# The input projection of a recurrent mixer layer, regrouped into seven products per pair of chunks

### What is the reference?

```python
mod = (c @ w_ada[l] + b_ada[l])[:, None, :]
sh1, sc1, g1, sh2, sc2, g2 = jnp.split(mod, 6, axis=-1)
h = rmsnorm(x, norm_pre_mix[l]) * (1 + sc1) + sh1
y, st1 = mixer(h, ...)                       # begins with the lines below
x = x + g1 * rmsnorm(y, norm_post_mix[l])
h = rmsnorm(x, norm_pre_ffn[l]) * (1 + sc2) + sh2
f = jnp.square(jax.nn.relu(h @ w_ff1[l])) @ w_ff2[l]
x = x + g2 * rmsnorm(f, norm_post_ffn[l])

# in mixer: 1024 -> 4120 columns
z = (h @ w_in + b_in).astype(F32)
mq, mk, mv, mo, mi, mf, gqkv, gg, gb, ga, hq, hf, hi, hg = split_cols(z)
xc = jnp.concatenate([buf0.astype(F32), gqkv], axis=1)
conv = jax.nn.silu(sum(cw[j] * xc[:, j:j + L] for j in range(CONV_W)))   # 4 taps
gq = l2norm(heads(gq, G_HEADS)) * HEAD_DIM ** -0.5
gk = l2norm(heads(gk, G_HEADS))
lf = jnp.logaddexp(jnp.log(lb), jnp.log1p(-lb) + jax.nn.log_sigmoid(hf))
# mo, gg, hg become output gates: sigmoid or silu
```

### Which lines change?

The prologue no longer makes `hi` and `lo`: it writes the first 704 tokens of h as four blocks into SBUF and the others to memory, with ACT doing half of every second tile's modulation. The projection is 3 groups of 704 tokens by 17 units; a unit is a pair of chunks (the first pairs the gate chunk with itself), done as seven products of four slices, 352 tokens and three matmuls. DVE makes sums of weights (first group) and differences of x, takes the low parts of weights and x, and adds up the seven results; convolutions, norms and gates are done for a pair and 704 tokens one to three units later, with the last columns carried to the next group. GpSimd issues the stores of z. Two smaller parts: the gate stage starts two of its eight `w_ada` loads ahead of a wait and finishes the modulation in two halves; and the last four units of the feed-forward add their results in SBUF to sums loaded before, with the final residual on GpSimd. The core of the diff:

```diff
-ADA_REST = [8, 9, 6, 7, 4, 5, 10, 11]
+ADA_REST = [8, 9, 10, 11, 6, 7, 4, 5]
+ADA_SECOND = [8, 9, 6, 7]
...
+W11, W12, W21, W22, WS1, WS2, WS4 = range(7)
+WS3 = W21
+X11, X12, X21, X22, XT1, XT2, XT4 = range(7)
+XT3 = X12
+W_OF = (W11, WS2, WS1, WS3, W12, WS4, W22)
+X_OF = (X11, XT2, XT1, XT3, X21, X22, XT4)
+W_PARTS = {0: (0, 0), 3: (1, 0), 4: (0, 1), 6: (1, 1)}
+X_QUARTERS = ((X12, 0, 1), (X11, 0, 0), (X22, 1, 1), (X21, 1, 0))
+DIFFERENCES = ((XT1, X12, X11), (XT3, X22, X12), (XT2, X22, XT1), (XT4, X21, XT2))
...
+            def modulate(t):
+                act.wait_ge(turned, t + 1)
+                act.wait_ge(placed, NC)
+                if t >= FIRST + HB:
+                    act.wait_ge(h_out[t % HB], 16 * len(range(FIRST + (t - FIRST) % HB, t, HB)))
+                for k in range(KT // 2, KT):
+                    for to, cols in places(t, k):
+                        ins = act.activation(to, pt[:, t % 2, k, cols], ACT.Identity, scale=keep["A1"][:, k, NB:NB + 1],
+                                             bias=keep["B1"][:, k, NB:NB + 1])
+                ins.then_inc(modded_act, 1)
...
+            def difference(j):
+                to, a, b = DIFFERENCES[j]
+                dve.wait_ge(modded, FIRST + 1)
+                dve.wait_ge(modded_act, acted(FIRST + 1))
+                if j >= 2:
+                    dve.wait_ge(diffs, 2 * j - 3)
+                dve.tensor_tensor(xp[:, to], xp[:, a], xp[:, b], ALU.subtract).then_inc(diffs, 1)
...
-            def split(t):
-                n, u = rows(t), t % 3
-                pool.wait_ge(hi_ready, t + 1)
-                pool.tensor_tensor(lo[:, :, t * P:t * P + n], h[:, u, :, 0:n], hi[:, :, t * P:t * P + n].bitcast(F32),
-                                   ALU.subtract).then_inc(lo_ready, 1)
...
+IN_PAIRS = [(0, 0), (22, 23), (1, 2), (3, 4), (24, 25), (5, 6), (7, 8), (26, 27), (9, 10), (11, 12), (28, 29), (14, 15),
+            (30, 13), (16, 17), (31, 32), (18, 19), (20, 21)]
+IN_UNITS = len(IN_PAIRS)
...
+        x_hi, x_lo = (sb(n, [P, PRODUCTS, KH * HALF_T], F32R) for n in ("x_hi", "x_lo"))
+        w_hi, w_lo = (sb(n, [P, PRODUCTS, CELL], F32R) for n in ("w_hi", "w_lo"))
+        Z0 = CONV - 1
+        z = sb("z", [P, 2, 2, Z0 + GRP_T])
+        ra, rb = (sb(n, [P, 2, GRP_T]) for n in ("ra", "rb"))
+        hist = sb("hist", [P, len(CHUNK_CONV), NB, Z0])
+        line = sb("line", [P, 2, NB, Z0 + NT])
+        carry = sb("carry", [P, len(CHUNK_CONV), Z0])
+        carry_f = sb("carry_f", [P, 2])
+        share = sb("share", [P, 2, P])
...
+            for n in range(UNITS):
+                for i, read in enumerate((p1_ready, p16_ready, c22_ready, p167_ready, c11_ready, c12_ready, c21_ready)):
+                    if n:
+                        pe.wait_ge(read, n)
+                    pe.wait_ge(wlo_ready, PRODUCTS * n + i + 1)
+                    if opens_block(n):
+                        pe.wait_ge(xlo_ready, PRODUCTS * group(n) + i + 1)
+                    dst = ps[:, i, 0:HALF_T]
+                    for k in range(KH):
+                        wh, wl = cell(w_hi, i)[:, k], cell(w_lo, i)[:, k]
+                        xh, xl = xcell(x_hi, i)[:, k], xcell(x_lo, i)[:, k]
+                        pe.matmul(dst, wh, xh, start=(k == 0), stop=False)
+                        pe.matmul(dst, wh, xl, start=False, stop=False)
+                        mm = pe.matmul(dst, wl, xh, start=False, stop=(k == KH - 1))
+                    mm.then_inc(prod, 1)
+                    if is_in(n - 2, 0, CHUNK_NORMED) and i in (1, 3, 5):
+                        head_sums(n - 2, *((0, 0), (0, 1), (1, 0))[i // 2])
+                    if is_in(n - 3, 0, CHUNK_NORMED) and i == 0:
+                        head_sums(n - 3, 1, 1)
...
+            def split_w(n, i):
+                if is_fresh(n) and W_OF[i] not in (W11, W12, W22):
+                    act.wait_ge(sums, 4 * (fresh_before(n) + 1))
+                else:
+                    act.wait_ge(w_in[n % 2][i], w_landed(n, i))
                 if n:
-                    act.wait_ge(gate_ready, n)
-                else:
-                    act.wait_ge(kept_stored, 64)
-                act.activation(ra[:, :], zr(p % 2), ACT.Sigmoid).then_inc(sig_ready, 1)
+                    act.wait_ge(prod, PRODUCTS * (n - 1) + i + 1)
+                act.activation(w_hi[:, i], wp[:, n % 2, W_OF[i]], ACT.Copy).then_inc(whi_ready, 1)
...
+            def affine(n, r):
+                c = IN_PAIRS[rank(n)][r]
+                for ready in ((c11_ready, c12_ready), (c22_ready, c21_ready))[r]:
+                    act.wait_ge(ready, n + 1)
+                act.activation(zr(n, r), zr(n, r), ACT.Identity, scale=keep["zcols"][:, 0, c:c + 1],
+                               bias=keep["zcols"][:, 1, c:c + 1]).then_inc(row[r], 1)
...
+            def sums_of(n):
+                m, k = wp[:, n % 2], 4 * fresh_before(n)
+                for i in W_PARTS:
+                    dve.wait_ge(w_in[n % 2][i], w_landed(n, i))
+                dve.tensor_tensor(m[:, WS1], m[:, W21], m[:, W22], ALU.add).then_inc(sums, 1)
+                dve.wait_ge(sums, k + 1)
+                dve.tensor_tensor(m[:, WS3], m[:, W11], m[:, W21], ALU.subtract).then_inc(sums, 1)
+                dve.tensor_tensor(m[:, WS2], m[:, WS1], m[:, W11], ALU.subtract).then_inc(sums, 1)
+                dve.wait_ge(sums, k + 3)
+                dve.tensor_tensor(m[:, WS4], m[:, W12], m[:, WS2], ALU.subtract).then_inc(sums, 1)
+
+            def difference(b, j):
+                to, a, c = DIFFERENCES[j]
+                for i in ((0, 1), (2,), (), (3,))[j]:
+                    dve.wait_ge(x_in[i], 16 * b)
+                if j >= 2:
+                    dve.wait_ge(diffs, 4 * b - 4 + 2 * j - 3)
+                dve.tensor_tensor(xp[:, to], xp[:, a], xp[:, c], ALU.subtract).then_inc(diffs, 1)
+
+            def split_w(n, i):
+                dve.wait_ge(whi_ready, PRODUCTS * n + i + 1)
+                dve.tensor_tensor(w_lo[:, i], wp[:, n % 2, W_OF[i]], w_hi[:, i].bitcast(F32), ALU.subtract).then_inc(wlo_ready, 1)
+
+            def split_x(b, i):
+                dve.wait_ge(xhi_ready, PRODUCTS * b + i + 1)
+                dve.tensor_tensor(x_lo[:, i], xp[:, X_OF[i]], x_hi[:, i].bitcast(F32), ALU.subtract).then_inc(xlo_ready, 1)
+
+            def conv_taps(n, r):
+                j, g = chunk_of(n, r) - C_CONVN[0], group(n)
+                zz, to, k = z[:, n % 2, r], ra[:, r], L(n)
...
-                        dve.tensor_scalar(rs, zh, wt, None, ALU.mult).then_inc(tap, 1)
+                        a = dve.tensor_scalar(to[:, 0:k], zz[:, 0:k], wt, None, ALU.mult)
+                    else:
+                        a = dve.scalar_tensor_tensor(to[:, 0:k], zz[:, t:t + k], wt, to[:, 0:k], ALU.mult, ALU.add)
+                    if k == GRP_T:
+                        if t == CONV - 1:
+                            a.then_inc(conv[r], 1)
+                        else:
+                            then(a)
...
+            def conv_silu(n, r):
+                dve.wait_ge(sig[r], user(n, r) + 1)
+                ins = dve.tensor_tensor(ra[:, r], ra[:, r], rb[:, r], ALU.mult)
...
+            sums_of(0)
+            for i in range(PRODUCTS):
+                split_w(0, i)
+                split_x(0, i)
+            sums_of(1)
+            for n in range(UNITS + 3):
+                c11, c12, c21, c22 = (z[:, n % 2, r, Z0 + h * HALF_T:Z0 + (h + 1) * HALF_T] for r in range(2) for h in range(2))
+                for i in range(PRODUCTS):
+                    if n < UNITS:
+                        dve.wait_ge(prod, PRODUCTS * n + i + 1)
+                        src = ps[:, i, 0:HALF_T]
+                    if n >= UNITS:
+                        pass
+                    elif i == P6:
+                        dve.wait_ge(p1_ready, n + 1)
+                        z_free(dve, n, 1)
+                        dve.tensor_tensor(c22, c11, src, ALU.add).then_inc(p16_ready, 1)
+                    elif i == P5:
+                        dve.wait_ge(p16_ready, n + 1)
+                        z_free(dve, n, 0)
+                        dve.tensor_tensor(c12, c22, src, ALU.add).then_inc(p165_ready, 1)
+                    elif i == P7:
+                        dve.tensor_tensor(c21, c22, src, ALU.add).then_inc(p167_ready, 1)
+                        dve.wait_ge(p165_ready, n + 1)
+                        dve.wait_ge(p167_ready, n + 1)
+                        dve.tensor_tensor(c22, c21, ps[:, P5, 0:HALF_T], ALU.add).then_inc(c22_ready, 1)
+                    elif i == P2:
+                        dve.tensor_tensor(c11, c11, src, ALU.add).then_inc(c11_ready, 1)
+                    elif i == P3:
+                        dve.tensor_tensor(c12, c12, src, ALU.add).then_inc(c12_ready, 1)
+                    elif i == P4:
+                        dve.wait_ge(c22_ready, n + 1)
+                        dve.tensor_tensor(c21, c21, src, ALU.add).then_inc(c21_ready, 1)
+                    if n + 1 < UNITS:
```

(245 more changed lines are left out.)

611 lines of the change are left out of this document (289 added, 322 removed).

### What did one profiled run look like?

The page is one execution under the profiler, slowest core; times in us unless marked ns, Lnnn a source line. Parts: engine busy times, 40 slices in busy tenths (PEclk is TensorE's granted clock), DMA queues, the critical chain, the costliest instruction groups (busy, mean ns, idle before and its releaser), DMA issues. The chain is left out here.

```text
span 3423.1 us, 56771 instructions
## 1 busy us (share of the span) xinstructions
PE 3103.4 (91%) x22069; PEld 2943.9 (86%) x22069; DVE 2188.7 (64%) x3718; ACT 1545.0 (45%) x2577; POOL 756.1 (22%) x860
## 2 busy tenths in 40 slices
PE   5999999999569999989577979999999999999996
PEld 5899999999558888888466859998999999999996
DVE  5232332212158888888555668889886789767885
ACT  5333423322045555555203446554366745566452
POOL 5000000000056666656200001111221122111121
PEclk8999999999779999999669989999999999999998
DMA  5132222322632322221305646767987688876797
GB/s 206 53 64 70 57 64 76 95 76 64 228 135 76 102 94 94 93 90 49 109 4 186 213 145 211 244 233 210 245 244 256 215 271 228 236 257 216 230 253 173
DMA packets 340349, 527.63 MB, mean 154 GB/s; under 512 B 56390, under 2 KB 212220, under 8 KB 335964
## 3 DMA queue, kind: packets, MB, share of 16 engines
q1 hardware_dynamic: 302132, 437.01, 40.2%
q0 software_dynamic: 36096, 69.23, 8.2%
q10 hardware_dynamic: 1856, 17.77, 1.3%
HBM read 346.86 MB, written 177.06 MB: 153 GB/s over the span
## 5 line engine op out<-in xcount | busy, mean ns | idle before, releaser
L2910 PE MATMUL ff_ps<-ff_x_hi,ff_w_hi 128*128 128x352 f32 x2688 | 875.5, 326 | 31.9 <-DVE ff_x_lo L3041 28.3
L2912 PE MATMUL ff_ps<-ff_x_hi,ff_w_lo 128*128 128x352 f32 x2688 | 866.9, 323 | 0.0
L2911 PE MATMUL ff_ps<-ff_x_lo,ff_w_hi 128*128 128x352 f32 x2688 | 865.9, 322 | 0.0
L2952 ACT ACTIVATE ff_w_hi<-ff_wp 128x512 fp32r<-128x512 f32 x672 | 418.0, 627 | 469.9 <-PE ff_ps L2912 447.1
L2910 PEld LDWEIGHTS ff_ps<-ff_x_hi,ff_w_hi 128*128 128x128 f32 x2688 | 507.7, 189 | 36.6 <-issue 32.6
L3037 DVE TENSOR_TENSOR ff_w_lo<-ff_wp,ff_w_hi 128x512 fp32r<-128x512 f32 x672 | 460.3, 688 | 113.9 <-ACT ff_w_hi L2952 110.5
L2911 PEld LDWEIGHTS ff_ps<-ff_x_lo,ff_w_hi 128*128 128x128 f32 x2688 | 510.1, 190 | 0.0
L2912 PEld LDWEIGHTS ff_ps<-ff_x_hi,ff_w_lo 128*128 128x128 f32 x2688 | 507.4, 189 | 0.0
L427 PE MATMUL pin_pz<-hi,pin_whi 128*128 128x424 f32 (+1 forms) x1320 | 469.0, 355 | 14.5 <-DVE pin_wlo L543 14.5
L428 PE MATMUL pin_pz<-lo,pin_whi 128*128 128x424 f32 (+1 forms) x1320 | 466.9, 354 | 0.0
L429 PE MATMUL pin_pz<-hi,pin_wlo 128*128 128x424 f32 (+1 forms) x1320 | 466.7, 354 | 0.0
(11 more groups left out here) (535 smaller groups left out, 5216.7 us busy)
## 6 DMA issues: line engine op xcount, KB each, us to landing
ff_wp<-in_w_unit SPq DMA_DIRECT2D x320, 256.0 KB, 4.3
ff_wp<-tmp_w_sums SPq DMA_DIRECT2D x256, 256.0 KB, 4.8
tmp_f<-ff_st POOLq DMA_DIRECT2D x192, 176.0 KB, 3.8
xp<-tmp_f SPq DMA_DIRECT2D x48, 704.0 KB, 9.2
tmp_yo<-ff_st POOLq DMA_DIRECT2D x192, 176.0 KB, 5.9
tmp_z<-pin_z SPq DMA_DIRECT2D x32, 1024.0 KB, 5.2
tmp_w_sums<-ff_wp SPq DMA_DIRECT2D x32, 768.0 KB, 5.8
mix_rb<-tmp_rows_p SPq DMA_DIRECT2D x16, 1152.0 KB, 6.8
```

What stands on the lines that cost most here:

```text
L2910: pe.matmul(dst, wh, xh, start=(k == 0), stop=False)
L2911: pe.matmul(dst, wh, xl, start=False, stop=False)
L2912: mm = pe.matmul(dst, wl, xh, start=False, stop=(k == KH - 1))
L2952: act.activation(w_hi[:, i], wp[:, n % 2, W_OF[i]], ACT.Copy).then_inc(whi_ready, 1)
```

### What were the times without the change?

| what | value |
|---|---|
| measured, median of 3 | 3413.93 us |
| profiled execution, own time | 3425.2 us |
| span of the profile | 3423.1 us |
| TensorE busy | 3103.4 us (91%) |
| DVE busy | 2188.7 us (64%) |
| ACT busy | 1545.0 us (45%) |
| GpSimd busy | 756.1 us (22%) |
| mean granted clock of TensorE | 0.953 |

### Faster or slower?

Slower: a run takes 1.9% more time than it did.

The kernel takes 3476.26 us (median of 4 runs, 3466.50 to 3483.81) against 3411.15 before: ratio 1.0186, 95% interval 1.0168 to 1.0205. It is slower by 65 us. The kernel before was timed again beside each set of runs, so its median is 3413.93 us ahead of the prediction, 3411.15 here and 3415.16 with the experiments. The profiled execution took 3479.52 us with a span of 3477.7 us, 54.6 us more than the span before, whose own execution (3425.2 us) was some 11 us above its median.

A forecast was written before the change was run, and what follows sets the result against it. The projection, bound by TensorE before, was to be bound by DVE in group 0. Savings of 10 (projection), 10 (prologue), 6 (gate stage) and 11 us (end), about 35 us, led from 3413.93 to 3,380 us, range 3,330 to 3,425.

The forecast's parts named there:

- the duration of the projection: Projection stage: groups of 290, 245 and 240 us plus 20 us make 795 us, 10 us less than before.
- a slower kernel as the lesser chance: Whole kernel: slower than before, chance 0.13, against 0.77 for faster and 0.10 for within 0.3%.
- start, changes and end: Projection: start-up, two changes of group and the trailing gates, counted as 20 us.
- DVE as the bound: Projection: DVE bounds group 0, 270 to 285 us against TensorE's 233; each later group has 225 us of DVE work.
- the 0.8 scaled from the long one: Projection's convolutions: one DVE pass takes 0.8 us, scaled from 2.35 us for 2048 columns to 704.
- TensorE's gain: Projection: 4284 matmuls at 0.158 us, 679 us instead of 754; TensorE alone would give back 75 us.
- The prologue: Prologue: without its splits on GpSimd it ends some 10 us sooner.
- The gate stage and the end: Gate stage: two weight loads start about 6 us earlier; end: sums on chip and residual off DVE, some 11 us.
- The way to the other side: Projection: waits among DVE, ACT and z stores stall every unit after a convolution 4 us more, giving 3,430 us.

### Why was the prediction wrong?

**The main cause of the loss** is the order of GpSimd's queue in the last of the three token groups. There the queue waits for a new pair's row and stores its end columns, in 12-byte pieces, ahead of the store that frees the convolution's buffer. DVE waited four times for that store, 54.4 us in all, and TensorE 57 us behind it (18.2, 18.1, 10.1 and 10.2). With nothing changed but these small stores and their wait put after the others, the kernel took 3429.05 us instead of 3476.26, 47 of the 65 us by which it was slower. The slow landing behind the small stores is the larger part: with only these stores late and the wait in its place it took 3445.39.

**The step that failed** is the duration of the projection, and in it the third group of tokens. 3,380 us were forecast, 3,330 to 3,425, with a slower kernel as the lesser chance. The prediction summed 290, 245 and 240 us for the three groups and 20 us for start, changes and end, 795 us against 805, and made waits on the stores of z its risk, not a term of the sum. The projection lasted 880.4 us; the groups took 274, 259 and 321. Only the last group has end columns to store, and its 321 us hold the four waits. The mended order takes 55.3 us off (825.1); the other 30 us are sizes: in that kernel the groups took 273, 257 and 268 us, the start 8 and the end 19.

**DVE as the bound was right in kind, too small in the later groups.** The prediction held that only the first group is bound by DVE, since 225 us of DVE work fit into 233 of TensorE. But the order inside a group counts, not the sum: TensorE takes a pair's head sums at a fixed place, and DVE must have convolved that pair by then. In the kernel with the mended order of stores TensorE waited there 36.2 us in nine places, 4 us each, while DVE was 83% busy in the second group (214.67 of 260 us). With three of the four convolution passes left out as well, that wait fell to 10.4 us and the time by 39 us, to 3389.73. A pass over 704 columns also took 0.95 us, not the 0.8 scaled from the long one.

**TensorE's gain was right and is real.** 0.158 us for a matmul of 352 columns was forecast and seen (317 in 50 us where nothing waits), but of the 75 us forecast TensorE's busy time fell by 40.5. The gaps cost clock: TensorE stood idle from 795.0 to 813.1 us, and from 800 to 817 us the granted clock was 0.50, 1.2 of 2.4 GHz; from 818 to 850 us, with TensorE busy for 31.15 of 32 us, it was 1.00 again. From 95 to 947 us it averaged 0.93, where the kernel before had 1.00 from 95 to 880. The rest of the gain went into the waits. With the stores mended and three convolution passes left out the projection took 780.1 us, 24 less than before the change: that is as much of the gain as a run here has shown.

**The prologue gave 1 us, not 10.** GpSimd's splits (39 us) did go, but GpSimd had not been the only full engine: between 60 and 80 us it was busy for all 20 us before, DVE for 18.13. DVE was still busy for 17.51 of them, with four differences of x at 1.62 us now among its work. That DVE is what holds the end of the prologue is read from these figures; no run tried it.

**The gate stage and the end were right in direction, too large together.** 17 us were forecast; with these two parts alone the kernel took 3409.47 us against 3415.16, 6 us. In the gate stage the two early loads are 4 MB ahead of the small inputs, and DVE's wait for those grew from 4.72 to 13.99 us (13.91 with the two parts alone). At the end TensorE's gap fell from 8.93 to 1.22 us, but the residual did not leave DVE's path: while GpSimd adds one tile's residual (2.38 us), DVE's norm of the next tile stands in an instruction on one column, 2.01 us where it takes 0.16 with GpSimd idle. So a tile takes 3.86 us, where DVE with both steps took 3.28 before (one tile's scaling to the next, 3406.13 to 3409.41): 2.9 us went back over the five steps between six tiles.

**The way to the other side** named in the prediction, waits among DVE, ACT and the z stores now issued by GpSimd, is what came, but in a different shape: 14 us in four places of one group, not 4 us after every convolution, and on top of these some 4 us at each pair's head sums.

Open: the last 14 us against the kernel before. By the traces the projection with the mended stores is 21 us longer than before (825.1 against 803.8): TensorE is busy 46 us less (735.0 against 781.1), but waits 54 us more after its first matmul (63.3 against 9.2), and the start and the end are 13 us longer. DVE's load accounts for the larger part of the waits; the 16 us of waits for x's low part at the changes of group and the longer end were not tried.

### What carries over to other kernels?

When stores move to another engine's queue, read that queue as a program in order: ahead of each store, which wait stands there, and which compute engine waits for that store's buffer? Put the stores that free a buffer first, and stores of a few bytes per piece last, where nobody waits. When work is moved to an engine with room on average, compare it with the deadline inside each unit, not with the sum over a group. And when a step goes to GpSimd to spare DVE, look at the duration of DVE's instructions beside it.

### What did the runs show of the hardware that was not expected?

Two stores of 1.5 and 12 KB in 12-byte pieces took 7.8 and 11.1 us to land (medians). Of the 320 and 32 KB stores issued behind them in the same queue, the second landed 13.2 us after its issue (720.53 to 733.69), against a median of 4.0 us for stores of that kind in the last group; with the small stores behind, DVE's wait for it shrank from 14.23 to 3.33 us. An instruction of DVE on one column with two inputs in SBUF took 2.01 us while GpSimd added two tiles of 128x1024, and 0.16 us with GpSimd idle. The mixers, the same code in all six traces, took from 846.7 to 861.3 us, so that a difference of ten microseconds in that stage between two single traces says nothing.
